# S5 input stored raw by ScalarE, its norm factor applied after the reordering

## The chip, the cores and the metric

One Trainium2 chip, all 8 cores. Each core computes 128 of 1024 output positions. The metric is the device time of the slowest core in microseconds (us).

## What is computed

A two-layer trunk over 16 meta tokens and 1024 positions, 1024 channels. The first layer normalises its input and projects it once into q, k, v, a gate, the S5 input `u` and an S5 gate. Only the part that the change touches:

```python
def _rmsnorm(x, g):
    xf = x.astype(jnp.float32)
    r = lax.rsqrt(jnp.mean(xf * xf, axis=-1, keepdims=True) + EPS)
    return (xf * r).astype(x.dtype) * g
# even layer
z = _rmsnorm(h, norm_g) @ w_in
q, k, v, g_sb, u, g_ssm = jnp.split(z, [...], axis=-1)
y = jax.nn.gelu(_s5_scan(u, ...))          # diagonal state space over positions
y = y * jax.nn.sigmoid(y @ w_glu + b_glu)
y_ssm = y * jax.nn.silu(g_ssm)
```

`r` is one number per position and so commutes with the projection: the kernel multiplies it in after the product. The second layer is a sliding-window attention between an input and an output projection.

## The kernel before

A float32 product is made of three matmuls: each weight tile is split by ScalarE into a rounded high part (`round_tile`, L213) and by VectorE or GpSimd into the rest (`rest_tile`, L220). A weight tile (128x1024) is loaded by SP into a stage slot (`send_tiles`, L199), in the order of `TILES`. A stage slot is free when its former tile's rest is done. A split slot (`SLOTS0`, `SLOTS1`) is free when TensorE has used its former tile. The order of work on each engine is written out by hand.

`input_stage` (to 129.4 us) is one block; the next begins when all engines are through. TensorE's order: the chunks `("u", t, c)` of four u tiles by three chunks of 352 positions, between them `("ms", j)` (matmuls of `ones` by diagonals of 1/rms, which lay the factor out over all partitions), then the gates `gs0` to `gs3`, `gb0` to `gb3`, transposes `w1` behind each `gb`, the 16 products `v` of the S5, and `z`. The results go through a ring of 8 PSUM banks: entry n waits until entry n-8 is emptied.

VectorE empties the u chunks (`keep_u`), times the factor `m.rinv`, into `uT`. ScalarE issues the DMA that stores a finished u tile in DRAM (L593). GpSimd reads it back reordered into `m.uj` (`move_u`, L506): once for tiles 0 to 2, once for tile 3. VectorE builds the S5 matrices between: `turn_inputs` (6 wide operations each call) to `ba_ready`, on which `w1` waits; then a loop over the eight gates with `scale_gate`, `rest_tile` and `turn_outputs`; then `bbd` from `bb`, signalled by `bb_kept`. ScalarE may empty a `v` bank only after `bb_kept`: the `v` results go to the place where `bb` was.

The last stage (`odd_stage`) ends with the output tiles `oo0` to `oo7`, in pairs: `begin_out(i)` needs both tiles of pair i and `m1_lo_done`; between the first and second of them stands `weigh(3)`; `end_out(i)` closes. VectorE makes their rests in `rest_to`.

Of the kernel before, what the change touches and what calls it, by code (L numbers as in the profile page):

```python
# [29 lines left out]
P = 128  # L30
# [51 lines left out]
NSPLIT = (3, 7)  # L82
SLOTS1 = [0, 1, 2, 3, 4, 5, 6, 0] + [3, 4] + [5, 6, 0, 1, 3, 4] * 3 + [5, 6, 0, 1, 7, 8]
# [94 lines left out]
def assign_slots(m):  # L178

    first = NT0 + NREADY  # L180
    m.stage_of = [i % NSTAGE[0] if i < first else (i - first + NSTAGE[0]) % NSTAGE[1] for i in range(len(TILES))]
    m.split_of = [(SLOTS0 + SLOTS1)[i] for i in range(len(TILES))]
    m.stage_prev, m.split_prev = ([max((t for t in range(i) if of[t] == of[i]), default=None) for i in range(len(TILES))]
                                  for of in (m.stage_of, m.split_of))
# [187 lines left out]
def input_stage(nc, m, a, area):  # L372
# [14 lines left out]
    def block_rows(t):  # L387
# [15 lines left out]
    dcol = area.take("d_col", G)  # L403
    ar, ai = aneg, m.p["ai"]
# [7 lines left out]
    ones_set = m.sem("ones_set")  # L412
# [4 lines left out]
    u_moved, dt_ready, c_copied, ba_ready, ca_ready, uq_done, w3_moved, b_used = (  # L417
        m.sem(x) for x in ("u_moved", "dt_ready", "c_copied", "ba_ready", "ca_ready", "uq_done",
# [11 lines left out]
    for key in order:  # L430
        plan.add(key, {"ms": "roots", "u": "dve", "gs": "dve", "gb": "dve"}.get(key[0], "act"))
# [7 lines left out]
    u_parts, z_parts, bb_kept = m.sem("u_parts"), m.sem("z_parts"), m.sem("bb_kept")  # L439

    with nc.Block() as block:  # L441
        @block.sync
        def _(sp):
            sp.dma_start(m.par, a["params"]).then_inc(params, 16)

            def piece(i):
                sp.dma_start(xr[i], a["x_cols"][i]).then_inc(x_loaded[i], 16)

            def row(t):
                if t >= NROW:  # L450
                    sp.wait_ge(row_squared, t - NROW + 1)
                sp.dma_start(xrow[t % NROW][0:block_rows(t)],
                             a["x_rows"][P * t:P * t + block_rows(t)]).then_inc(x_row_loaded[t % NROW], 16)

            piece(0)
            send_tiles(m, sp, 1)
            piece(1)
            send_tiles(m, sp, 2)
            piece(2)
            piece(3)  # L460
            send_tiles(m, sp, 3)
            row(0)
            row(1)
            row(2)
            row(3)
            piece(4)
            piece(5)
            send_tiles(m, sp, 4)
            row(4)
            row(5)  # L470
            sp.dma_start(braw, a["b_states"]).then_inc(b_loaded, 16)
            sp.dma_start(craw, a["c_states"]).then_inc(c_loaded, 16)
            sp.dma_start(dcol[0:GC], a["d_cols"]).then_inc(d_loaded, 16)

            send_tiles(m, sp, 5)
            for t in range(6, NBLK):
                row(t)
            send_tiles(m, sp, last_tile + 2)
            sp.wait_ge(u_moved, 16 * 2 * TC)

        @block.gpsimd
        def _(pool):
# [18 lines left out]
            def move_u(t0, t1):  # L501

                for t in range(t0, t1):
                    pool.wait_ge(u_saved[t], 16)
                for j in range(TC):
                    pool.dma_start(m.uj[GC * j:GC * j + GC, 8 * t0:8 * t1, :],  # L506
                                 u_dram[t0:t1].rearrange("t (g c) j s -> j c (t g) s", c=GC)[j]).then_inc(u_moved, 16)
# [9 lines left out]
        def _(act):  # L517
# [24 lines left out]
            def keep_factor(j):  # L542
                n = index["ms", j]
                w = min(3 * P, LT - 3 * P * j)
                ring.wait_filled(act, n)
                act.activation(m.rinv[:, 3 * P * j:3 * P * j + w], ring.bank(n)[:, 0:w], ACT.Copy,
                               scale=-1.0).then_inc(ring.emptied["roots"], 1)
# [13 lines left out]
            x_high(5)  # L561
            keep_factor(0)
# [3 lines left out]
            take_roots(1)  # L566
            round_tile(m, act, TILE["u3"])
            keep_factor(1)
            square_row(6)
            round_tile(m, act, TILE["gs0"])  # L570
            square_row(7)
            square_row(8)
            take_roots(2)
            round_tile(m, act, TILE["gs1"])
            keep_factor(2)
            act.wait_ge(c_loaded, 16)
# [6 lines left out]
            for key in act_order:  # L583
# [3 lines left out]
                if key[0] == "u":  # L587
                    _, t, c = key
                    if t == NU and c == 0:
                        round_tile(m, act, TILE["gs2"])  # L590
                    if c == NCHUNK - 1:
                        ring.wait_emptied(act, n)
                        act.dma_start(u_dram[t], uT[t % NU]).then_inc(u_saved[t], 16)  # L593
                elif key[0] in ("gs", "gb"):
                    g, i = (4, key[1]) if key[0] == "gs" else (0, key[1])
                    if TILE["gs0"] + 3 + (i if g else i + 4) <= TILE["v1"]:
                        round_tile(m, act, TILE["gs0"] + 3 + (i if g else i + 4))
# [23 lines left out]
        def _(pe):  # L621
# [7 lines left out]
            for key in order:  # L629
                n = index[key]  # L630
                if key[0] == "ms":
                    ring.wait_free(pe, n)
                    for t in range(3 * key[1], 3 * key[1] + 3):
                        pe.wait_ge(laid, t + 1)
                        w, o = block_rows(t), P * (t % 3)
                        last = nc.tensor.matmul(ring.bank(n)[:, o:o + w], m.ones[0:w], diagonal[t % 3][0:w, 0:w], start=True,
                                                stop=True, skip_group_check=True)
# [21 lines left out]
                elif key[0] == "v":  # L659
                    g2 = key[1]  # L660
                    if g2 == 0:
                        pe.wait_ge(u_moved, 16 * 2 * TC)
# [22 lines left out]
        def _(dve):  # L685
# [33 lines left out]
            def invert(j):  # L719
                v = m.rrow[:, 3 * j:3 * j + 3]  # L720
                dve.wait_ge(consts, 7)
                dve.wait_ge(rooted, j + 1)
                dve.reciprocal(v, v).then_inc(inverted, 1)
                dve.wait_ge(inverted, j + 1)
                for t in range(3 * j, 3 * j + 3):
                    if t == 3 * j and j >= 1:
                        ring.wait_filled(dve, index["ms", j - 1])
                    w = block_rows(t)
                    dve.tensor_scalar(diagonal[t % 3][0:w, 0:w], m.ident[0:w, 0:w], m.rrow[0:w, t:t + 1], None,
                                      ALU.mult).then_inc(laid, 1)  # L730
# [18 lines left out]
            def keep_u(t, c):  # L749
                n = index["u", t, c]  # L750
                if c == 0 and t >= NU:
                    dve.wait_ge(u_saved[t - NU], 16)
                ring.wait_emptied(dve, index["ms", c])
                ring.wait_filled(dve, n)
                z = ring.bank(n)[:, 0:CHUNK].rearrange("p (c j) -> p c j", j=TC)
                w = m.rinv[:, CHUNK * c:CHUNK * (c + 1)].rearrange("p (c j) -> p c j", j=TC)
                s0 = META // TC + CHUNK * c // TC
                out = uT[t % NU].rearrange("p j c -> p c j")
                if c < NCHUNK - 1:
                    tt(out[:, s0:s0 + CHUNK // TC], z, w, ALU.mult).then_inc(ring.emptied["dve"], 1)  # L760
                else:

                    n0 = (CHUNK - 2 * META) // TC
                    mc = META // TC
                    tt(out[:, s0:s0 + n0], z[:, 0:n0], w[:, 0:n0], ALU.mult).then_inc(u_parts, 1)
                    tt(out[:, NSEQ:NCH], z[:, n0:n0 + mc], w[:, n0:n0 + mc], ALU.mult).then_inc(u_parts, 1)
                    dve.wait_ge(u_parts, 2 * (t + 1))
                    tt(out[:, 0:mc], z[:, n0 + mc:n0 + 2 * mc], w[:, n0 + mc:n0 + 2 * mc],
                       ALU.mult).then_inc(ring.emptied["dve"], 1)

            def scale_gate(key):
                n = index[key]
                ring.wait_filled(dve, n)
# [37 lines left out]
            keep_u(0, 0)  # L811
            keep_u(1, 0)
# [13 lines left out]
            keep_u(0, 1)  # L826
            keep_u(1, 1)
            keep_u(2, 0)
            keep_u(2, 1)
# [41 lines left out]
            keep_u(0, 2)  # L871
            keep_u(1, 2)
            rest_tile(m, dve, TILE["gs1"])
            keep_u(2, 2)
            turn_inputs(0, 2)
            keep_u(3, 0)
            keep_u(3, 1)
            rest_tile(m, dve, TILE["gs2"])
            keep_u(3, 2)
            turn_inputs(2, 3)  # L880
            turn_inputs(5, 2)
            dve.nop().then_inc(ba_ready, 1)
            gates = [("gs", i) for i in range(4)] + [("gb", i) for i in range(4)]
            for i, key in enumerate(gates):
                rest = TILE["gs0"] + 3 + i
# [3 lines left out]
                if i == 1:  # L889
                    dve.wait_ge(c_copied, 2)  # L890
                if i % 2:
                    turn_outputs(i, 2)
            for r in range(2):
                dve.wait_ge(u_saved[r + 1], 16)
                c.link(dve.memset(bbd[r], 0.0))
                for e in range(2):
                    half = slice(NST * e, NST * e + NST)
                    ins = dve.tensor_copy(bbd[r][half, :, ODD * e:ODD * e + GC], bb[r][half])
            ins.then_inc(bb_kept, 1)
            dve.nop().then_inc(ca_ready, 1)  # L900
            dve.wait_ge(u_moved, 16 * 2 * TC)
# [705 lines left out]
def odd_stage(nc, m, a, area):  # L1607
# [130 lines left out]
    with nc.Block() as block:  # L1738
# [192 lines left out]
        def _(act):  # L1931
# [91 lines left out]
            pair_round(act, "oo", 3)  # L2023
            round_mix(1)
            for i in range(NPR):
# [31 lines left out]
        def _(dve):  # L2057
# [140 lines left out]
            maxima(2)  # L2198
            normalise(2)
# [5 lines left out]
            split_probs(2)  # L2205
            apply_gates(0)
            apply_gates(1)
            mix_rest(0)
            split_probs(3)
            apply_gates(2)  # L2210
            rest_to(TILE["oo6"])
            apply_gates(3)
            rest_to(TILE["oo7"])
            mix_rest(1)
# [76 lines left out]
```

## Time and profile before

| | us |
|---|---|
| time, median of 3 runs (444.5, 445.01, 478.72) | 445.01 |
| time of the profiled execution | 446.21 |
| its span, slowest core (core 2) | 444.5 |
| spans of the other cores | 440.6 to 444.2 |

On core 2 TensorE is busy 392.5 us (88%), VectorE 303.9 (68%), ScalarE 202.9 (46%), GpSimd 61.3 (14%). A share over the span hides that the input stage has another limit than its neighbours; it is read by stretches.

### The profile page before, as it was taken

To read this page: it belongs to the slowest core of one execution; us is meant where nothing else is said; L and a number is where in the kernel's file an instruction comes from. 1 tells how busy PE (TensorE), PEld (TensorE's weight loads), DVE (VectorE), ACT (ScalarE), POOL (GpSimd) and SP (SyncE) were. 2 spreads that over 40 slices of the span, in tenths; PEclk is the share of its full clock that TensorE was granted. 3 is DMA by queue.
4 is the path that set the end of the run, shared out by engine and by line. 5 is a ranking of instruction groups with operands and counts; after the bars stand their busy time and mean duration, and the time that the engine had idled before them with its cause. 6 is when DMAs were issued, how large, how long until landed. Compare 5 with 4: busy or idle time off the path is not lost. (4 is left out here: it accounts for less than half of the span.)

```text
span 444.5 us, 7977 instructions; the slowest of 8 cores (440.6 to 444.5 us)
## 1 busy us (share of the span) xinstructions
PE 392.5 (88%) x3167; PEld 359.9 (81%) x3167; DVE 303.9 (68%) x681; ACT 202.9 (46%) x387; POOL 61.3 (14%) x57
## 2 busy tenths in 40 slices
PE   0799996786779999899999999999997998899677
PEld 0799996785779999899997697566697998889367
DVE  6866879679649999533432045899965567968790
ACT  5764602254560320332423145686745567757820
POOL 1000004300131050024520100121200340000000
PEclk9999999689699999899999999899996999899869
DMA  7997268962027230012300005071200455843031
GB/s 176 332 324 237 97 194 140 209 152 77 0 26 80 99 96 2 0 49 66 124 2 1 0 1 190 1 262 54 96 1 1 153 181 207 300 156 96 0 96 47
DMA packets 16853, 48.08 MB, mean 108 GB/s; under 512 B 5504, under 2 KB 6016, under 8 KB 16672
## 3 DMA queue, kind: packets, MB, share of 16 engines
q1 hardware_dynamic: 15472, 43.24, 31.8%
q0 software_dynamic: 768, 2.16, 3.2%
q10 hardware_dynamic: 576, 2.16, 1.6%
q8 instruction: 25, 0.41, 0.4%
q14 instruction: 12, 0.10, 0.1%
HBM read 43.69 MB, written 2.69 MB: 104 GB/s over the span
## 5 line engine op out<-in xcount | busy, mean ns | idle before, releaser
L234 PE MATMUL wide<-x_hi,w_hi_a 128*128 128x352 f32 (+1 forms) x224 | 72.5, 324 | 19.9 <-DVE w_lo_a L220 19.9
L234 PE MATMUL wide<-x_lo,w_hi_a 128*128 128x352 f32 (+1 forms) x224 | 70.8, 316 | 0.0
L234 PE MATMUL wide<-x_hi,w_lo_a 128*128 128x352 f32 (+1 forms) x224 | 70.6, 315 | 0.0
L234 PEld LDWEIGHTS wide<-x_hi,w_hi_a 128*128 128x128 f32 x224 | 44.4, 198 | 20.3 <-issue 13.9
L220 POOL TENSOR_TENSOR w_lo_a<-w_raw,w_hi_a 128x1024 fp32r<-128x1024 f32 x13 | 33.7, 2595 | 118.2 <-ACT w_hi_a L213 118.2
L213 ACT ACTIVATE w_hi_a<-w_raw 128x1024 fp32r<-128x1024 f32 x32 | 33.4, 1051 | 32.5 <-PE bank L234 14.3
L234 PEld LDWEIGHTS wide<-x_lo,w_hi_a 128*128 128x128 f32 x224 | 44.5, 199 | 0.0
L234 PEld LDWEIGHTS wide<-x_hi,w_lo_a 128*128 128x128 f32 x224 | 44.4, 198 | 0.0
L1036 PE MATMUL wide<-w_hi_a,x_hi 128*128 128x256 f32 (+1 forms) x104 | 30.2, 290 | 4.5 <-PEq L441 2.5
L1036 PE MATMUL wide<-w_lo_a,x_hi 128*128 128x256 f32 (+1 forms) x104 | 30.1, 289 | 0.0
L1036 PE MATMUL wide<-w_hi_a,x_lo 128*128 128x256 f32 (+1 forms) x104 | 29.8, 287 | 0.0
L220 DVE TENSOR_TENSOR w_lo_a<-w_raw,w_hi_a 128x1024 fp32r<-128x1024 f32 x19 | 23.2, 1220 | 9.4 <-ACT w_hi_a L213 9.4
L1153 DVE TENSOR_TENSOR k_or_s<-wide,inverse_root 128x352 f32<-128x352 f32 x10 | 5.1, 523 | 33.0 <-PE wide L234 33.0
L1553 DVE TENSOR_TENSOR_SCAN stick<-stick,zero 128x896 f32<-128x896 f32 (+2 forms) x12 | 25.7, 2142 | 0.0
L1374 PE MATMUL wide<-k_or_s,ca 128*128 128x512 f32 (+2 forms) x48 | 23.7, 618 | 0.0
L1036 PEld LDWEIGHTS wide<-w_hi_a,x_hi 128*128 128x128 f32 (+1 forms) x104 | 19.6, 189 | 4.9 <-issue 2.7
L234 PE MATMUL bank<-x_hi,w_hi_a 128*128 128x352 f32 (+1 forms) x64 | 20.7, 323 | 2.1 <-DVE w_lo_a L220 2.1
L1153 DVE TENSOR_TENSOR k_or_s<-k_or_s,s_rows 128x848 f32<-128x848 f32 (+6 forms) x28 | 20.6, 734 | 1.0
L234 PE MATMUL bank<-x_lo,w_hi_a 128*128 128x352 f32 (+1 forms) x64 | 20.2, 316 | 0.0
L234 PE MATMUL bank<-x_hi,w_lo_a 128*128 128x352 f32 (+1 forms) x64 | 20.2, 315 | 0.0
L1036 PEld LDWEIGHTS wide<-w_hi_a,x_lo 128*128 128x128 f32 (+1 forms) x104 | 19.8, 191 | 0.1
L1036 PEld LDWEIGHTS wide<-w_lo_a,x_hi 128*128 128x128 f32 (+1 forms) x104 | 19.6, 189 | 0.0
(378 smaller groups left out, 1047.0 us busy)
## 6 DMA issues: line engine op xcount, KB each, us to landing
w_raw<-w_even SPq DMA_DIRECT2D x24, 512.0 KB, 4.2
x_ring<-w_odd SPq DMA_DIRECT2D x12, 512.0 KB, 3.9
ca<-x_rows SPq DMA_DIRECT2D x8, 512.0 KB, 10.7
w_raw<-w_odd SPq DMA_DIRECT2D x6, 512.0 KB, 3.9
x_ring<-wo_odd SPq DMA_DIRECT2D x5, 512.0 KB, 4.4
x_ring<-x_cols SPq DMA_DIRECT2D x3, 704.0 KB, 10.3
k_or_s<-x_cols SPq DMA_DIRECT2D x3, 704.0 KB, 13.3
w_raw<-wo_even SPq DMA_DIRECT2D x4, 512.0 KB, 5.5
```

The lines of the kernel that those rows point to most:

```text
L213: act.activation(m.split[m.split_of[i]][0], m.stage[m.stage_of[i]], ACT.Copy).then_inc(m.w_hi, 1)
L220: eng.tensor_tensor(lo, m.stage[m.stage_of[i]], hi.bitcast(F32), ALU.subtract).then_inc(lo_done(m, i)[0], 1)
L234: ins = nc.tensor.matmul(out, w[:, k], x[:, k, cols], start=(k == 0 and n == 0), stop=(k == KD - 1 and n == 2))
L1036: last = nc.tensor.matmul(out, x[:, k, cols], w[:, 0:2, k, :], start=(k == 0 and j == 0), stop=(k == KD - 1 and j == 2))
L1153: return dve.tensor_tensor(o, x, y, op)
L1374: nc.tensor.matmul(z[:, c], qd[:, i, :], m.kT[:, i // 3, c], start=True, stop=True, skip_group_check=True)
L1553: return dve.tensor_tensor_scan(back, back, zero.broadcast_to((P, n)), first, ALU.mult, ALU.add)
```

## The change

Four parts.

- ScalarE empties the u chunks with plain copies and issues the store of a tile right behind its last chunk. VectorE's 12 `keep_u` go. VectorE instead multiplies the reordered `m.uj` by the factor in two operations (`scale_u`): 24 groups by 132 after `gs3`, 8 groups by 132 after `gb1`. `v` waits for these.
- That needs the factor by position within a group of 8. Nine more small products of TensorE in `ms` make it, from nine more small VectorE operations (`picked`) and two reductions; ScalarE copies it in four operations (`rinv_j`).
- `gs0`, `gs1`, `gb0` and `gb1` are loaded into stage slots 4 and 5, whose space held pieces of x. Their loads leave earlier, and so do those behind them. `rest_tile(gs3)` moves ahead of `turn_inputs(5, 2)`, the later rests move one gate up, and `keep_inputs` (the `bbd` copies) moves from behind the gates to behind `gb1`.
- In the last stage two more split slots, and the rests of `oo0` to `oo5` placed earlier on VectorE; `oo7` is rounded after `round_mix(1)`.

```diff
-NSPLIT = (3, 7)
-SLOTS1 = [0, 1, 2, 3, 4, 5, 6, 0] + [3, 4] + [5, 6, 0, 1, 3, 4] * 3 + [5, 6, 0, 1, 7, 8]
+NSPLIT = (3, 9)
+SLOTS1 = [0, 1, 2, 3, 4, 5, 6, 7] + [3, 4] + [5, 6, 7, 8, 0, 1, 3, 4] * 2 + [5, 6, 7, 8, 0, 1, 9, 10]
...
+    for name, slot in (("gs0", 4), ("gs1", 5), ("gb0", 4), ("gb1", 5)):
+        m.stage_of[TILE[name]] = slot
...
+            sp.wait_ge(x_lo_done, NPIECE // 2)
+            send_tiles(m, sp, 6)
...
+            def keep_u(t, c):
...
+                if c < NCHUNK - 1:
+                    act.activation(out[:, s0:s0 + CHUNK // TC], z, ACT.Copy).then_inc(ring.emptied["u"], 1)
...
+                    ring.wait_emptied(act, n)
+                    act.dma_start(u_dram[t], uT[t % NU]).then_inc(u_saved[t], 16)
...
+                        last = nc.tensor.matmul(ring.bank(n)[:, o:o + w8], picked[t % 3][0:w].rearrange("p j c -> p (j c)"),
+                                                eights[0:w, 0:w8], start=True, stop=True, skip_group_check=True)
...
-                    if g2 == 0:
-                        pe.wait_ge(u_moved, 16 * 2 * TC)
+                    if g2 in (0, 4 * NU):
+                        pe.wait_ge(u_scaled, 1 if g2 == 0 else 2)
...
+            def scale_u(part, lo, hi):
+                dve.wait_ge(u_moved[part], 16 * TC)
+                dve.wait_ge(factors, 4)
+                ring.wait_emptied(dve, index["ms", 2])
+                tt(m.uj[:, lo:hi], m.uj[:, lo:hi], bc(rinv_j, 1, hi - lo), ALU.mult).then_inc(u_scaled, 1)
...
+                if i == 3:
+                    scale_u(0, 0, 8 * NU)
+                elif i == 5:
+                    scale_u(1, 8 * NU, G)
+                    keep_inputs()
...
             normalise(1)
             split_probs(0)
             maxima(2)
+            rest_to(TILE["oo1"])
...
             split_probs(2)
+            rest_to(TILE["oo2"])
...
             split_probs(3)
+            rest_to(TILE["oo3"])
             apply_gates(2)
-            rest_to(TILE["oo6"])
+            rest_to(TILE["oo5"])
             apply_gates(3)
+            mix_rest(1)
             rest_to(TILE["oo7"])
-            mix_rest(1)
```

## Rows read from the trace of the kernel before

**Rows 1.** Busy time by stretch of the input stage: length, engines (instructions), clock, DMA, GB/s.
```profile
13.76:73.58 59.82, 59.38 (x378) 58.80 (x378) 46.98 (x134) 29.87 (x52) 4.85 (x8) 1.00 0.71 215
73.58:79.72 6.14, 0.01 (x2) 0.00 (x1) 5.92 (x10) 1.16 (x2) 0.00 (x0) 0.85 1.04 230
79.72:113.46 33.74, 25.66 (x216) 24.54 (x216) 26.70 (x44) 11.56 (x22) 4.17 (x8) 0.85 0.56 130
113.46:129.44 15.98, 13.12 (x128) 12.89 (x128) 5.67 (x32) 10.09 (x25) 3.55 (x2) 0.83 0.00 1
```

**Rows 2.** Timeline of VectorE, input stage: start, us, operation, idle before.
```profile
76.72 1.29 DVE L689 TENSOR_TENSOR k_or_s<-k_or_s,x_ring 128x512 f32<-128x512 f32 x2
78.16 0.38 DVE L689 TENSOR_TENSOR mix<-bank,inverse_root 128x208 f32<-128x208 f32 x1
...
89.40 1.22 DVE L220 TENSOR_TENSOR w_lo_a<-w_raw,w_hi_a 128x1024 fp32r<-128x1024 f32 x1 [4.11 <-ACT w_hi_a L213]
...
106.25 0.37 DVE L689 TENSOR_TENSOR mix<-wide,inverse_root 128x208 f32<-128x208 f32 x1
...
110.58 0.70 DVE L895 MEMSET s_rows<- 128x768 f32 x1 [0.23 <-DVE ca L689]
```

**Rows 3.** Groups by form of VectorE, 8 to 130 us: count, busy, mean ns, idle.
```profile
L220 DVE TENSOR_TENSOR w_lo_a<-w_raw,w_hi_a 128x1024 fp32r<-128x1024 f32 x14 | 17.1, 1221 | 9.4 <-ACT w_hi_a L213 9.4
...
L689 DVE TENSOR_TENSOR ca<-ca,a_powers 128x512 f32<-128x512 f32 x8 | 5.5, 683 | 0.0
L689 DVE TENSOR_TENSOR s_rows<-wide,inverse_root 128x352 f32<-128x352 f32 x6 | 4.4, 811 | 0.9 <-ACT inverse_root L546 0.9
...
L729 DVE TENSOR_SCALAR ca<-ident,inverse_root_rows 128x128 f32<-128x128 f32 x8 | 1.8, 283 | 0.1
...
L1153 DVE TENSOR_TENSOR s_rows<-k_or_s,a_powers 128x848 f32<-128x848 f32 x1 | 1.0, 1042 | 0.3 <-PEq L441 0.3
```

**Rows 4.** Timeline of ScalarE, input stage.
```profile
36.57 0.49 ACT L546 ACTIVATE inverse_root<-wide 128x384 f32<-128x384 f32 x1 [2.46 <-PE wide L636]
...
65.60 1.06 ACT L213 ACTIVATE w_hi_a<-w_raw 128x1024 fp32r<-128x1024 f32 x1 [10.62 <-PE bank L234]
...
88.32 1.06 ACT L213 ACTIVATE w_hi_a<-w_raw 128x1024 fp32r<-128x1024 f32 x1 [7.96 <-DMA w_raw<-w_even]
...
113.46 0.39 ACT L608 ACTIVATE k_or_s<-bank 128x264 f32<-128x264 f32 x1 [5.64 <-DVE uT L898]
```

**Rows 5.** Timeline of GpSimd: issues of the two reordering moves.
```profile
66.56 4.85 POOL L506 DMA_DIRECT2D v_or_u<-u_reorder  x8 [63.80 <-DMA u_reorder<-uT]
83.41 4.17 POOL L506 DMA_DIRECT2D v_or_u<-u_reorder  x8 [12.00 <-DMA u_reorder<-s_rows]
```

**Rows 6.** Line 506 alone: from issue to landing, both moves together.
```profile
DMA to landing us min/median/max: 5.8/6.6/16.2
```

**Rows 7.** Line 1759, products of one column: ns min/median/max, first and last start.
```profile
L1759 PE MATMUL bank<-ident,root_h x6: 166/230/250, 368.6 to 369.0; 128*128 128x1 f32 x4, 128*80 128x1 f32 x2
```

**Rows 8.** A stretch of the `v` products, columns as in group 1.
```profile
116.00:118.00 2.00, 2.00 (x22) 2.00 (x21) 1.79 (x15) 1.02 (x4) 0.00 (x0) 0.50 0.00 0
```

**Rows 9.** Timeline of VectorE near the end.
```profile
408.82 0.16 DVE L2161 TENSOR_TENSOR den<-den,sink_exp 128x4 f32<-128x4 f32 x1 [2.00 <-ACT sink_exp L1984]
...
418.11 1.39 DVE L2185 TENSOR_TENSOR mix<-mix,bank 64x512 f32<-64x512 f32 x2 [1.49 <-ACT mix L2018]
...
423.74 3.48 DVE L220 TENSOR_TENSOR w_lo_b<-x_ring,w_hi_b 128x1024 fp32r<-128x1024 f32 x3
```

**Rows 10.** Stretches near the end, columns as in group 1.
```profile
421.52:425.05 3.53, 0.00 (x1) 0.03 (x1) 3.53 (x5) 0.54 (x1) 0.00 (x0) 0.50 0.09 10
425.05:430.54 5.49, 5.49 (x24) 4.76 (x25) 5.49 (x5) 2.12 (x2) 0.00 (x0) 0.60 0.59 187
430.54:441.80 11.26, 11.23 (x96) 11.02 (x95) 3.02 (x5) 1.40 (x3) 0.00 (x0) 1.00 0.08 27
```

**Rows 11.** Timeline of ScalarE near the end: the rounding of `oo6`.
```profile
427.29 1.06 ACT L213 ACTIVATE split_x<-w_raw 128x1024 fp32r<-128x1024 f32 x1 [5.23 <-DMA w_raw<-wo_odd]
```

More of the change, by code:

```diff
@@ L403, in input_stage @@
     dcol = area.take("d_col", G)
+    picked = [m.vc0[:, GG + P * i:GG + P * (i + 1)].rearrange("p (j c) -> p j c", j=TC) for i in range(3)]
+    of_eight, eights = m.vc0[:, GG + 3 * P:GG + 3 * P + TC], m.vc0[:, GG + 3 * P + TC:GG + 3 * P + TC + P // TC]
+    rinv_j = m.vc0[:, 3 * GG:3 * GG + NCH]
     ar, ai = aneg, m.p["ai"]
@@ L411, in input_stage @@
     consts, zi_sem, steps = (m.sem(x) for x in ("consts", "zeroed", "steps"))
-    ones_set = m.sem("ones_set")
+    u_moved = [m.sem("u_moved") for _ in range(2)]
+    ones_set, factors = m.sem("ones_set"), m.sem("factors")
     x_row_loaded = [m.sem("x_row_loaded") for _ in range(NROW)]
@@ L416, in input_stage @@
     u_saved = [m.sem("u_saved") for _ in range(4)]
-    u_moved, dt_ready, c_copied, ba_ready, ca_ready, uq_done, w3_moved, b_used = (
-        m.sem(x) for x in ("u_moved", "dt_ready", "c_copied", "ba_ready", "ca_ready", "uq_done",
+    dt_ready, c_copied, ba_ready, ca_ready, uq_done, w3_moved, b_used = (
+        m.sem(x) for x in ("dt_ready", "c_copied", "ba_ready", "ca_ready", "uq_done",
                            "w3_moved", "b_used"))
@@ L430, in input_stage @@
     for key in order:
-        plan.add(key, {"ms": "roots", "u": "dve", "gs": "dve", "gb": "dve"}.get(key[0], "act"))
+        plan.add(key, {"ms": "roots", "u": "u", "gs": "dve", "gb": "dve"}.get(key[0], "act"))
     ring = m.ring(m.banks, plan)
@@ L438, in input_stage @@
     last_tile = TILE["v1"]
-    u_parts, z_parts, bb_kept = m.sem("u_parts"), m.sem("z_parts"), m.sem("bb_kept")
+    z_parts, bb_kept, u_scaled, u_kept = m.sem("z_parts"), m.sem("bb_kept"), m.sem("u_scaled"), m.sem("u_kept")
     with nc.Block() as block:
@@ L473, in _ @@
             sp.dma_start(dcol[0:GC], a["d_cols"]).then_inc(d_loaded, 16)
-            send_tiles(m, sp, 5)
             for t in range(6, NBLK):
@@ L478, in _ @@
             send_tiles(m, sp, last_tile + 2)
-            sp.wait_ge(u_moved, 16 * 2 * TC)
+            for part in u_moved:
+                sp.wait_ge(part, 16 * TC)
         @block.gpsimd
@@ L506, in move_u @@
                     pool.dma_start(m.uj[GC * j:GC * j + GC, 8 * t0:8 * t1, :],
-                                 u_dram[t0:t1].rearrange("t (g c) j s -> j c (t g) s", c=GC)[j]).then_inc(u_moved, 16)
+                                 u_dram[t0:t1].rearrange("t (g c) j s -> j c (t g) s", c=GC)[j]).then_inc(u_moved[t0 // NU], 16)
             move_u(0, NU)
@@ L546, in keep_factor @@
                 act.activation(m.rinv[:, 3 * P * j:3 * P * j + w], ring.bank(n)[:, 0:w], ACT.Copy,
-                               scale=-1.0).then_inc(ring.emptied["roots"], 1)
+                               scale=-1.0).then_inc(factors, 1)
+                c, o = 3 * P // TC, META // TC
+                k = min(c, NCH - o - c * j)
+                act.activation(rinv_j[:, o + c * j:o + c * j + k], ring.bank(n)[:, 3 * P:3 * P + k], ACT.Copy).then_inc(
+                    ring.emptied["roots"] if j < 2 else factors, 1)
+                if j == 2:
+                    act.activation(rinv_j[:, 0:o], ring.bank(n)[:, 3 * P + k:3 * P + k + o], ACT.Copy).then_inc(
+                        ring.emptied["roots"], 1)
+            def keep_u(t, c):
+                n = index["u", t, c]
+                if c == 0 and t >= NU:
+                    act.wait_ge(u_saved[t - NU], 16)
+                ring.wait_filled(act, n)
+                z = ring.bank(n)[:, 0:CHUNK].rearrange("p (c j) -> p c j", j=TC)
+                s0 = META // TC + CHUNK * c // TC
+                out = uT[t % NU].rearrange("p j c -> p c j")
+                if c < NCHUNK - 1:
+                    act.activation(out[:, s0:s0 + CHUNK // TC], z, ACT.Copy).then_inc(ring.emptied["u"], 1)
+                else:
+                    n0, mc = (CHUNK - 2 * META) // TC, META // TC
+                    act.activation(out[:, s0:s0 + n0], z[:, 0:n0], ACT.Copy).then_inc(u_kept, 1)
+                    act.activation(out[:, NSEQ:NCH], z[:, n0:n0 + mc], ACT.Copy).then_inc(u_kept, 1)
+                    act.activation(out[:, 0:mc], z[:, n0 + mc:n0 + 2 * mc], ACT.Copy).then_inc(ring.emptied["u"], 1)
+                    act.wait_ge(u_kept, 2 * (t + 1))
+                    ring.wait_emptied(act, n)
+                    act.dma_start(u_dram[t], uT[t % NU]).then_inc(u_saved[t], 16)
             act.wait_ge(ones_set, 1)
@@ L561, in _ @@
             x_high(5)
+            keep_u(0, 0)
+            keep_u(1, 0)
+            keep_u(0, 1)
             keep_factor(0)
@@ L566, in _ @@
             take_roots(1)
+            keep_u(1, 1)
+            keep_u(2, 0)
+            keep_u(2, 1)
             round_tile(m, act, TILE["u3"])
@@ L569, in _ @@
             square_row(6)
+            keep_u(0, 2)
             round_tile(m, act, TILE["gs0"])
@@ L573, in _ @@
             take_roots(2)
+            keep_u(1, 2)
             round_tile(m, act, TILE["gs1"])
             keep_factor(2)
+            keep_u(2, 2)
             act.wait_ge(c_loaded, 16)
@@ L588, in _ @@
                     _, t, c = key
-                    if t == NU and c == 0:
+                    if t < NU:
+                        continue
+                    keep_u(t, c)
+                    if c == NCHUNK - 1:
                         round_tile(m, act, TILE["gs2"])
-                    if c == NCHUNK - 1:
-                        ring.wait_emptied(act, n)
-                        act.dma_start(u_dram[t], uT[t % NU]).then_inc(u_saved[t], 16)
+                        round_tile(m, act, TILE["gs3"])
                 elif key[0] in ("gs", "gb"):
                     g, i = (4, key[1]) if key[0] == "gs" else (0, key[1])
-                    if TILE["gs0"] + 3 + (i if g else i + 4) <= TILE["v1"]:
-                        round_tile(m, act, TILE["gs0"] + 3 + (i if g else i + 4))
+                    if TILE["gs0"] + 4 + (i if g else i + 4) <= TILE["v1"]:
+                        round_tile(m, act, TILE["gs0"] + 4 + (i if g else i + 4))
                     ring.wait_emptied(act, n)
@@ L633, in _ @@
                     for t in range(3 * key[1], 3 * key[1] + 3):
-                        pe.wait_ge(laid, t + 1)
+                        pe.wait_ge(laid, 2 * (t + 1))
                         w, o = block_rows(t), P * (t % 3)
-                        last = nc.tensor.matmul(ring.bank(n)[:, o:o + w], m.ones[0:w], diagonal[t % 3][0:w, 0:w], start=True,
-                                                stop=True, skip_group_check=True)
+                        nc.tensor.matmul(ring.bank(n)[:, o:o + w], m.ones[0:w], diagonal[t % 3][0:w, 0:w], start=True,
+                                         stop=True, skip_group_check=True)
+                        o, w8 = 3 * P + P // TC * (t % 3), w // TC
+                        last = nc.tensor.matmul(ring.bank(n)[:, o:o + w8], picked[t % 3][0:w].rearrange("p j c -> p (j c)"),
+                                                eights[0:w, 0:w8], start=True, stop=True, skip_group_check=True)
                     last.then_inc(ring.filled, 1)
@@ L721, in invert @@
                 dve.wait_ge(consts, 7)
+                if j == 0:
+                    every = m.ident.rearrange("p (k j) -> p k j", j=TC)
+                    dve.tensor_reduce(of_eight, every.rearrange("p k j -> p j k"), AX_X, ALU.add)
+                    c.link(dve.tensor_reduce(eights, every, AX_X, ALU.add))
                 dve.wait_ge(rooted, j + 1)
@@ L729, in invert @@
                     dve.tensor_scalar(diagonal[t % 3][0:w, 0:w], m.ident[0:w, 0:w], m.rrow[0:w, t:t + 1], None,
+                                      ALU.mult).then_inc(laid, 1)
+                    dve.tensor_scalar(picked[t % 3][0:w], bc(of_eight[0:w], 2, GC), m.rrow[0:w, t:t + 1], None,
                                       ALU.mult).then_inc(laid, 1)
@@ L747, in prepare_radius @@
                     c.link(tt(m.ap[:, l + 1, 0], s2, s3, ALU.subtract))
[L749 to L769, printed above, removed]
             def scale_gate(key):
                 n = index[key]
+                ring.wait_emptied(dve, index["ms", 2])
                 ring.wait_filled(dve, n)
@@ L810, in _ @@
             x_low(5)
-            keep_u(0, 0)
-            keep_u(1, 0)
             invert(1)
@@ L825, in _ @@
             rest_tile(m, dve, TILE["u3"])
[L826 to L829, printed above, removed]
             tt(s3, ar, ar, ALU.mult)
@@ L869, in turn_outputs, with keep_inputs @@
                 turn(m.ca, lo, n, pr, pi, [m.ca[:, r, :, 0] for r in range(2)], t_out, (ALU.add, ALU.subtract))
-            keep_u(0, 2)
-            keep_u(1, 2)
             rest_tile(m, dve, TILE["gs1"])
-            keep_u(2, 2)
             turn_inputs(0, 2)
-            keep_u(3, 0)
-            keep_u(3, 1)
+            turn_inputs(2, 3)
             rest_tile(m, dve, TILE["gs2"])
-            keep_u(3, 2)
-            turn_inputs(2, 3)
+            rest_tile(m, dve, TILE["gs3"])
             turn_inputs(5, 2)
             dve.nop().then_inc(ba_ready, 1)
+            def scale_u(part, lo, hi):
+                dve.wait_ge(u_moved[part], 16 * TC)
+                dve.wait_ge(factors, 4)
+                ring.wait_emptied(dve, index["ms", 2])
+                tt(m.uj[:, lo:hi], m.uj[:, lo:hi], bc(rinv_j, 1, hi - lo), ALU.mult).then_inc(u_scaled, 1)
+            def keep_inputs():
+                for r in range(2):
+                    dve.wait_ge(u_saved[r + 1], 16)
+                    c.link(dve.memset(bbd[r], 0.0))
+                    for e in range(2):
+                        half = slice(NST * e, NST * e + NST)
+                        ins = dve.tensor_copy(bbd[r][half, :, ODD * e:ODD * e + GC], bb[r][half])
+                ins.then_inc(bb_kept, 1)
             gates = [("gs", i) for i in range(4)] + [("gb", i) for i in range(4)]
             for i, key in enumerate(gates):
-                rest = TILE["gs0"] + 3 + i
+                rest = TILE["gs0"] + 4 + i
                 scale_gate(key)
@@ L890, in _ @@
                     dve.wait_ge(c_copied, 2)
+                if i == 3:
[3 more added lines that the diff above has]
+                    keep_inputs()
                 if i % 2:
                     turn_outputs(i, 2)
[L893 to L899, printed above, removed]
             dve.nop().then_inc(ca_ready, 1)
-            dve.wait_ge(u_moved, 16 * 2 * TC)
+            dve.wait_ge(u_scaled, 2)
             dve.tensor_copy(m.uq, m.uj[:, :, NCH - NYC:NCH]).then_inc(uq_done, 1)
@@ L2022, in _ @@
             gates.wait_filled(act, gate_index["og", 1])
-            pair_round(act, "oo", 3)
+            round_tile(m, act, TILE["oo6"])
             round_mix(1)
+            round_tile(m, act, TILE["oo7"])
             for i in range(NPR):
```

## The prediction

> **What bounds the kernel now.** I read the page first: TensorE is busy 88% of the span, so wherever it runs without a gap an edit on another engine buys nothing. I then cut the input stage at TensorE's gaps. The reader is to see three limits [rows 1]. From 13.76 to 73.58 TensorE is full (59.38 of 59.82 us). From 73.58 to 79.72 it does nothing, VectorE works 5.92 of 6.14 us. From 79.72 to 113.46 VectorE is busy 26.70 of 33.74 us, and from 113.46 ScalarE and TensorE empty and make `v` and `z` to the end of the stage, 15.98 us. The timelines name the waits. The gap at 73.58 is the rest of `gs3`, which stands on VectorE behind the second `turn_inputs`, ending at 78.0, and the scaling of `gs0` [rows 2]. ScalarE takes its first `v` at 113.46 after 5.64 us of idling for VectorE's `bb_kept` [rows 4]. So from 73 us on, the path is VectorE's own order of work: what ends it is the `bbd` copies, 110.58 to 113.46. All engines cross the block's end together; what the input stage saves moves everything behind it forward unchanged.
>
> The same reading at the end: TensorE stands 3.53 us before `begin_out(0)`, at half clock, while VectorE is busy throughout, and then works 16.7 us without a break [rows 10]. It waits for the rests of `oo0` and `oo1`, whose group ends here with three more rests, 3.48 us [rows 9].
>
> **The change, part by part.**
>
> *The u chunks leave VectorE.* Eight of 352 columns at 811 ns, in sequence about 0.73 each (two rows' ends overlap), and four of 320 in three pieces at about 0.9 make 5.8 + 3.6 = 9.4 us [rows 3]. For ScalarE a 352-column copy lies between the 264-column one at 0.39 and the 384-column one at 0.49 [rows 4]; I take 0.47. Its output is strided, which no row of ScalarE shows; VectorE's rows with that stride and a PSUM source run at 811 ns, and I keep twice 0.47 as the upper end. 12 copies are 5.6 us, 11 at worst. They lie in ScalarE's slack: it waited 10.62 us before 65.60 and is busy half of the first stretch [rows 1, 4]. If that cover were gone, the rounding of `gs2` would be late next, and TensorE behind it.
>
> *What is added to VectorE before `ba_ready`.* Nine `picked` operations of 128x128, priced by the 283 ns row, in sequence about 0.2: 1.8 us; two reductions, about 0.5 as an estimate from the same row [rows 3]. They stand where VectorE waits for ScalarE, except three in `invert(2)`.
>
> *TensorE's nine products.* Two instructions each; six one-column instructions of line 1759 take 0.64 us from the first's start to the next work, so three products cost 0.6 and nine 1.8 us at most; from below, nothing, if they hide in the weight loads [rows 7]. I take 0.8 to the end of `gs2`, since 0.4 us of it falls where TensorE already waited for a diagonal. TensorE then ends `gs2` at 74.4 instead of 73.58.
>
> *`rest(gs3)` ahead of `turn_inputs(5, 2)`.* ScalarE can round `gs3` when TensorE has used `gs0`, by my addition at 69.3; VectorE makes its rest at 70.3 to 71.5. TensorE no longer stops at 74.4. VectorE without the u chunks has 2.4 us to spare before this rest, so it, not the sum of the removed work, sets the time: `turn_inputs(5, 2)`, 3.8 us, ends at 75.3 against 78.0. Of 9.4 us removed only 2.7 reach this point.
>
> *VectorE from there to the scaling of `gb2`*, on which ScalarE's emptying now hangs, as the banks of `w1` 4 to 7 and `v` stand behind it in ScalarE's order: seven scalings at 0.29, 2.0 (row of 0.37, less the overlap); six rests at 1.14 in sequence, 6.9; three `turn_outputs`, six operations of 512 columns at 0.6 in sequence and two links, 3.87 each, 11.6; the `bbd` copies 2.9 [rows 2, 3]; and the two `scale_u`. 512 columns take 683 ns and 848 take 1042: 1.07 ns a column. 24x132 = 3168 columns are 3.4 us and 1056 are 1.2: 4.6 [rows 3]. Sum 28.0, to 103.3. From below each column could cost half of that, 2.3 us less; from above, with a broadcast operand, the PSUM rate of 811 ns for 352 columns, 9.7 us for the pair, 5.1 more. I take the middle, since the operands are of the same kind.
>
> *The idle time in it.* Before, VectorE idled 4.11 us and 2.1 more for weight tiles that landed late; ScalarE waited 7.96 us for one [rows 2, 4]. The four early stage slots send `gb0` and `gb1` before 58 us, and `gb2` at 70, 11 us before it was. I charge 1.0 us for `v1`, whose rounding on ScalarE now stands behind the emptying of `gb0` and two `w1`. So `gb2` is scaled at 104.3. The store of u tile 2 leaves at 57 instead of 59.4 and its reordering move, issued from 66.56 and landing within 16.2, starts near 62.5 [rows 5, 6]: landed by 80 to 84, needed at 85.0. The second is issued by 86, lands in 6.6, needed at 96. Queued behind these two waits on VectorE are the gates, on which ScalarE and TensorE's banks hang.
>
> *The end of the stage.* ScalarE takes the first `v` at 107.0 instead of 113.46. But only two of the `v` can be made before `gb2`'s bank is free, where eight were before. TensorE idles before it and comes back at half clock, as the stretch at 116 shows with 0.50, four matmuls in 0.88 us [rows 8]. At 0.88 for five and 0.55 for nine, `v15` ends at 114.0 and its copy at 114.4, against 120.6: 6.2 us. `z` is as before. If the clock stays low for all fourteen, 104.4 + 12.3 = 116.7, and the gain is 3.5. I take 6.2.
>
> *The end of the kernel.* The rests of `oo0` and `oo1` move into 2.00 us of waiting (cost 0.2), that of `oo2` into 1.49 us (free), that of `oo3` behind `split_probs(3)` [rows 9]. `begin_out(0)` starts at 421.5 instead of 425.05. Rests of `oo6` and `oo7` now wait behind `mix_rest(1)`: with `weigh(3)` through at 427.0, `apply_gates(3)` 427.7, `m1` rounded 428.4, its rest 429.1, two rests to 431.4. TensorE is ready for `begin_out(3)` at 430.7, so 0.7 us of the 3.5 is given back: 2.8. If the half clock ends sooner, since TensorE has no gap, it is 3.5. `oo6`'s load, which ScalarE awaited 5.23 us, leaves 15 us sooner [rows 11]. I take 3.1.
>
> Sum: 6.2 + 3.1 = 9.3. The profiled execution took 446.21 (span 444.5), 1.2 above the median 445.01; 436.9 in its terms, 435.7 against the median.
>
> **A rule against it.** GpSimd issued the first move while VectorE ran tensor operations between buffers in SBUF, at 528 to 730 ns an issue [rows 6]. The Trainium skill, SBUF — State Buffer, section "SBUF: two separate sides", says that a DMA issued by GpSimd has its descriptors written through a port that VectorE holds for the whole of certain operations. By that rule, if `turn_inputs` held it, each issue would end with an operation. As a mechanism of this kernel: the longest operation in the way is about 0.95 us, 8 are 7.6 against 4.85 [rows 5], and the move would land 2.8 later, 86.8 at worst against 85.0: gain 7.5 and 437.5. The rows show issues shorter than that. Chance 0.03, with the second rival.
>
> **The rivals.**
> - *The low clock stays, or small waits of ScalarE add up* (its order now holds u chunks, roundings and two DMA issues in a row): 3.5 + 2.8 = 6.3, 438.7. For it: the clock of 0.50 over 5 us after each long stop. Against: before, it came back within 5 us. Chance 0.22, the rule's included.
> - *VectorE gains nothing*: `scale_u` at the PSUM rate and 1 us of waits eat the stage's 6.2; only the end is left: 442. For it: no row shows that broadcast. Chance 0.12.
> - *The u move arrives late, slower than before.* VectorE stands at the second `scale_u` for `u_moved[1]`, and gates, `v` and `z` behind it. Each us past 96 costs one; it cancels the whole gain 9.3 us later, landing at 105.3. The store of u tile 3 queued 14.5 us behind the first move before; a second such queue would do it, 446 to 455. Against: before, both moves had landed when `v` began at 103.1. Chance 0.06.
> - *Better*: VectorE finds no wait and the full clock at the end: 10.5 to 13, about 433. Chance 0.08.
>
> **How the numbers follow.** My forecast, 9.3 us with 433.5 to 438, has 0.52. A measurement can tell about 2%, that is 436.1. Of the forecast's 0.52 I put 0.40 under it; with the better case 0.48 faster. Within 2%: 0.12 + 0.22 + 0.12 = 0.46. Slower 0.06. The range 432 to 443 takes in all but the last and the far tails, some 0.12.
>
> **What would show it.** TensorE without a gap from 13.8 to 80. First `v` copy near 107, `v15` near 114, the block's end near 123. Two `scale_u` of 3.4 and 1.2 us without a wait before them. TensorE's gap before `begin_out(0)` gone. Wrong would be: a wait for the move before `scale_u`, rests that wait for ScalarE before 73 us, or ScalarE copies of 0.8 us.

## The result and the profile after

The time went from 445.07 us (median of 4 runs, 444.5 to 478.72) to 437.95 us (median of 4, 437.95 to 438.77). The ratio is 0.9848, 95% interval 0.9833 to 0.9862: 1.5% faster, under the 2% that counts as a difference here, and outside its own interval of no change. The run at 478.72 is a disturbed one and takes no part in the ratio. 437.95 lies within the stated 432 to 443 and 2.25 above the stated 435.7.

The slowest core is now core 0 with a span of 436.2 us; before it was core 2 with 444.5. Line numbers below are those of the changed kernel: L222 is `rest_tile`, L215 `round_tile`, L736 the two-operand operations of VectorE, L573 and L576 to L578 ScalarE's `keep_u`, L683 the nine added products.

Busy time by stretch of the input stage, core 0 after, columns as in [rows 1]:

```profile
13.76:75.10 61.34, 60.70 (x397) 60.40 (x396) 45.12 (x131) 39.69 (x77) 4.86 (x8) 1.00 0.85 237
75.10:79.72 4.62, 4.62 (x43) 4.61 (x43) 4.41 (x8) 1.71 (x3) 0.00 (x0) 1.00 0.97 203
79.72:107.89 28.17, 17.98 (x151) 17.09 (x151) 26.57 (x40) 9.83 (x19) 4.18 (x8) 0.81 0.37 106
107.89:124.01 16.12, 13.84 (x158) 13.58 (x154) 7.17 (x35) 10.52 (x26) 3.51 (x2) 0.90 0.01 2
```

Four things differ from [rows 1]. The stretch in which TensorE stood still before 79.72 is now full (4.62 of 4.62 us). ScalarE's part of the first stretch grew from 29.87 to 39.69 us. VectorE is still the busy engine to 107.89, 26.57 of 28.17 us, where it idled 7.0 of 33.7 us before. And TensorE works only 17.98 of 28.17 us there: the limit moved to an earlier end, it did not change hands.

The timeline of VectorE after, from the end of `turn_inputs` to `gb2`'s scaling:

```profile
69.67 2.50 DVE L222 TENSOR_TENSOR w_lo_a<-w_raw,w_hi_a 128x1024 fp32r<-128x1024 f32 x2 [2.46 <-ACT w_hi_a L215]
...
76.13 0.38 DVE L736 TENSOR_TENSOR mix<-bank,inverse_root 128x208 f32<-128x208 f32 x1 [0.21 <-DVE k_or_s L736]
...
85.81 3.45 DVE L736 TENSOR_TENSOR v_or_u<-v_or_u,s_query 128x3168 f32<-128x3168 f32 x1
...
95.77 1.23 DVE L222 TENSOR_TENSOR w_lo_a<-w_raw,w_hi_a 128x1024 fp32r<-128x1024 f32 x1 [0.94 <-ACT w_hi_a L215]
96.92 1.25 DVE L736 TENSOR_TENSOR v_or_u<-v_or_u,s_query 128x1056 f32<-128x1056 f32 x1
...
105.02 0.66 DVE L736 TENSOR_TENSOR mix<-wide,inverse_root 128x208 f32<-128x208 f32 x2
```

It answers to [rows 2]. The rests of `gs2` and `gs3` stand together at 69.67, after 2.46 us of waiting for ScalarE. The two `scale_u` (3.45 and 1.25 us) have no wait in front of them. From there to 105.02 the one wait of VectorE for a rounded tile is 0.94 us; the 4.11 us one is gone. ScalarE itself still waits 4.57 us for a load before it rounds a tile at 89.68, and VectorE's rest of that tile, at 93.33, has no wait for it.

The timeline of ScalarE and of TensorE after:

```profile
107.89 0.41 ACT L652 ACTIVATE k_or_s<-bank 128x264 f32<-128x264 f32 x1
...
114.83 0.39 ACT L652 ACTIVATE k_or_s<-bank 128x264 f32<-128x264 f32 x1
```

```profile
93.56 0.66 PE L669 MATMUL wide<-ident,k_or_s 128*128 128x128 f32 x2 [5.41 <-DVE mix L736]
...
105.54 0.94 PE L715 MATMUL wide<-v_or_u,x_ring 128*64 128x132 f32 x6 [4.79 <-DVE mix L736]
...
124.20 0.36 PE L1071 MATMUL wide<-w_hi_a,x_hi 128*128 128x256 f32 x1 [2.47 <-PEq L447]
```

The two lines of ScalarE are its first and its last copy of a `v`. The first is at 107.89 instead of 113.46 [rows 4]. TensorE stands still twice for a scaled gate, 5.41 us for the bank of `gb0` and 4.79 us for that of `gb2`. The next stage begins at 124.20.

Near the end TensorE's wait of 3.53 us before `begin_out(0)` is 0.53, and a new wait of 2.28 us stands before `begin_out(3)`:

```profile
416.26 0.36 PE L1805 MATMUL wide<-w_hi_b,mix_hi 128*128 128x256 f32 x1 [0.53 <-DVE mix_lo L2226]
...
425.78 0.47 PE L1805 MATMUL wide<-split_x,mix_hi 128*128 128x256 f32 x2 [2.28 <-DVE split_x L222]
```

**Where the time went, core by core.** The core with the longest span changed, and the two cores had not been alike before. These numbers are read from each core's own timeline, in one execution before and one after: the start of TensorE's first product after the input stage; the time from there to VectorE's first `mix_rest` (`mix_lo`); the time from there to VectorE's last copy of output rows.

| core | stage end, before | after | middle, before | after | end part, before | after |
|---|---|---|---|---|---|---|
| 0 | 126.92 | 124.20 | 290.01 | 291.22 | 21.91 | 18.13 |
| 1 | 127.02 | 124.15 | 290.73 | 291.19 | 21.71 | 18.12 |
| 2 | 129.59 | 122.53 | 290.61 | 291.34 | 21.61 | 18.14 |
| 3 | 126.80 | 123.37 | 290.00 | 291.27 | 21.94 | 18.13 |
| 4 | 126.99 | 122.27 | 292.53 | 291.37 | 21.98 | 18.11 |
| 5 | 126.89 | 122.28 | 290.03 | 290.56 | 21.97 | 18.12 |
| 6 | 125.54 | 122.33 | 290.60 | 290.57 | 21.75 | 18.13 |
| 7 | 126.72 | 122.45 | 289.51 | 291.02 | 21.95 | 18.14 |

The means are 127.06 and 122.95 (saved 4.1), 290.5 and 291.1 (lost 0.6), 21.85 and 18.13 (saved 3.7). That is 7.2 us, and the mean of the eight spans fell by 7.3, from 442.1 to 434.8. The profiled executions differ by 446.21 - 437.95 = 8.26. The extra us is core 2: before, it left the input stage 2.7 us behind the median of the others.

That lag has two parts. The first stands in a row of ScalarE, its first copy of the factor (`inverse_root`). Core 2 makes it at 36.57 before [rows 4], the other cores between 34.82 and 35.56. So core 2 was 1.3 us behind their median ahead of every wait for the late weight tiles. After, the same lag lies on two other cores: core 0 and core 1 make this copy at 36.63 and 36.55, the rest between 35.17 and 36.09, core 2 at 35.57. The lag is made in TensorE's first products. On all cores they begin 0.29 us apart at first and 0.16 later. The slow pace ends at 15.7 to 17.4 us on most cores, but at 19.5 on core 2 before, and at 18.6 and 18.5 on cores 0 and 1 after. These rows are of core 2 before (L234 is a product's line there), two at the slow pace and two at the later one, and then the copy of the factor on core 0 after:

```profile
19.18 0.49 PE L234 MATMUL wide<-x_hi,w_hi_a 128*128 128x352 f32 x1
19.47 0.49 PE L234 MATMUL wide<-x_lo,w_hi_a 128*128 128x352 f32 x1
...
20.11 0.32 PE L234 MATMUL wide<-x_lo,w_hi_a 128*128 128x352 f32 x1
20.27 0.32 PE L234 MATMUL wide<-x_hi,w_lo_a 128*128 128x352 f32 x1
```

```profile
36.63 0.49 ACT L554 ACTIVATE inverse_root<-wide 128x384 f32<-128x384 f32 x1 [0.87 <-PE wide L683]
```

The granted clock reads 1.00 in stretches of 2 us from 14 us on, on every core, so why the slow pace lasts longer on some is open. In the four executions after, the longest span was that of core 0, of core 6, of cores 0 and 7, and of core 5, 436.2 to 437.0 us: the slowest core is another one from execution to execution, and its span hardly moves.

The second part comes from the late weight tiles. From the copy of the factor to the first `v`, core 2 took 76.89 us before and the others 74.95 to 76.26 (median 75.24). The sum of ScalarE's waits for tiles does not show which core loses: it was 13.0 us on core 2, of which 7.96 at once [rows 4], but also 11 on cores 1 and 3, which were not late. After, this way takes 71.24 to 71.38 us on all eight cores. So late tiles no longer set one core apart there, and the gain by core is 3.7 to 5.6 us, 4.3 on the mean.

### The profile page after: what moved, and what is told of

Read it like the earlier page. It is cut to its first block and busy times, and to the rows that moved or that the text cites. A ratio compares the mean times of both kernels' runs of the same rounds, so it can differ in the third digit from the quotient of the medians.

```text
span 436.2 us, 8029 instructions; the slowest of 8 cores (433.6 to 436.2 us)
## 1 busy us (share of the span) xinstructions
PE 391.0 (90%) x3185; PEld 359.4 (82%) x3185; DVE 303.3 (70%) x674; ACT 212.4 (49%) x411; POOL 60.5 (14%) x57
## 5 line engine op out<-in xcount | busy, mean ns | idle before, releaser
L236 PE MATMUL wide<-x_hi,w_hi_a 128*128 128x352 f32 (+1 forms) x224 | 72.0, 322 | 13.2 <-DVE w_lo_a L222 13.2
L222 POOL TENSOR_TENSOR w_lo_a<-w_raw,w_hi_a 128x1024 fp32r<-128x1024 f32 x13 | 32.8, 2532 | 120.3 <-ACT w_hi_a L215 120.3
L215 ACT ACTIVATE w_hi_a<-w_raw 128x1024 fp32r<-128x1024 f32 x25 | 26.1, 1053 | 12.9 <-DMA w_raw<-w_even 7.1
L1156 ACT ACTIVATE squares<-k_or_s 128x352 f32<-128x352 f32 x12 | 5.9, 494 | 28.7 <-DVE k_or_s L1188 28.6
L222 DVE TENSOR_TENSOR w_lo_b<-x_ring,w_hi_b 128x1024 fp32r<-128x1024 f32 x16 | 19.2, 1218 | 0.7 <-ACT w_hi_b L215 0.7
L236 PE MATMUL bank<-x_hi,w_lo_a 128*128 128x352 f32 (+1 forms) x64 | 19.5, 304 | 0.0
## 6 DMA issues: line engine op xcount, KB each, us to landing
k_or_s<-x_cols SPq DMA_DIRECT2D x3, 704.0 KB, 14.2
```

The lines of the kernel that those rows point to most:

```text
L215: act.activation(m.split[m.split_of[i]][0], m.stage[m.stage_of[i]], ACT.Copy).then_inc(m.w_hi, 1)
L222: eng.tensor_tensor(lo, m.stage[m.stage_of[i]], hi.bitcast(F32), ALU.subtract).then_inc(lo_done(m, i)[0], 1)
L236: ins = nc.tensor.matmul(out, w[:, k], x[:, k, cols], start=(k == 0 and n == 0), stop=(k == KD - 1 and n == 2))
L1156: act.activation(squares[u % 2][:, 0:w], dst, ACT.Square).then_inc(squared, 1)
```

## The experiments

No kernel beyond these two was run. What follows is read from the two traces; where it names a cause it is the one that the trace names as the releaser of a wait, and no run took that cause away to test it. How much of the gain belongs to which of the four parts is therefore argued and not shown. Not tried were the three runs that would separate the parts: the rests of the last stage moved alone, the early stage slots alone, and the ScalarE copies alone.

## Why the prediction was right or wrong

**The u chunks.** They left VectorE, and the cost fell in ScalarE's slack as forecast. The price on ScalarE was wrong: I took 0.47 us for a copy of 352 columns, and it takes 828 ns (six of them; groups by form of ScalarE, core 0, 8 to 130 us).

```profile
L573 ACT ACTIVATE s_rows<-wide 128x352 f32<-128x352 f32 x6 | 4.6, 828 | 4.5 <-PE wide L236 4.5
...
L652 ACT ACTIVATE k_or_s<-wide 128x264 f32<-128x264 f32 x12 | 4.4, 407 | 0.9 <-PE wide L715 0.5
```

In sequence the start-to-start distance is 0.60 to 0.64 us (40.57, 41.17, 41.81). The upper end I had kept, 0.94, is the one that it is near to, and VectorE's 811 ns for the same shapes [rows 3] was the better row. Here the harm stayed away: the group waited 4.5 us for TensorE. But the copies of the last u tile pushed the rounding of `gs2` back to 68.51, where it was at 65.60 on core 2 [rows 4], and VectorE waited 2.46 us for it before its rest at 69.67. So two of the listed signs of a wrong forecast came, "ScalarE copies of 0.8 us" and "rests that wait for ScalarE before 73 us". Neither reached the path, since the rounding of `gs3` right behind waits for TensorE until 69.86 in any case, and TensorE had no gap.

**The nine products** are the step that failed. I took 0.8 us up to the end of `gs2`, between nothing and 1.8, because part would hide behind a wait for a diagonal. The first `ms` of core 0 after:

```profile
35.19 0.38 PE L680 MATMUL wide<-ca,ones 128*128 128x128 f32 x2
35.41 0.29 PE L683 MATMUL wide<-s_query 128*128 128x16 f32 x2
35.55 0.47 PE L680 MATMUL wide<-ca,ones 128*128 128x128 f32 x2
35.86 0.29 PE L683 MATMUL wide<-s_query 128*128 128x16 f32 x2
36.00 0.47 PE L680 MATMUL wide<-ca,ones 128*128 128x128 f32 x2
36.30 0.29 PE L683 MATMUL wide<-s_query 128*128 128x16 f32 x2
36.45 0.41 PE L236 MATMUL bank<-x_hi,w_hi_a 128*128 128x352 f32 x1
```

From 35.19 to 36.45 is 1.26 us for what took 0.59 (35.70 to 36.29). The second `ms` is the same, the third went from 0.95 to 1.50, and the wait before it from 0.44 to 0.64 since VectorE had three more operations to do first. Together 0.67 + 0.68 + 0.55 + 0.2 = 2.1 us instead of 0.8, of which core 0 had 0.5 in hand as it reached the first `ms` at 35.19 instead of 35.70. So nothing hid, and six instructions for three products cost 0.67, near the 0.64 of the row that I had [rows 7]. The 0.8 did not follow from the terms that I gave either: 1.8 by that row less 0.4 for the wait is 1.4. This is on the path: ScalarE could round `gs3` only when TensorE had used `gs0`. The timeline of ScalarE after has that rounding:

```profile
69.86 1.06 ACT L215 ACTIVATE w_hi_a<-w_raw 128x1024 fp32r<-128x1024 f32 x1 [0.28 <-PE bank L236]
```

It was put at 69.3. VectorE's rests end at 72.1 instead of the forecast 71.5, `turn_inputs` at 75.9 instead of 75.3, `gb2` is scaled at 105.0 instead of 104.3 and the first `v` copied at 107.9 instead of 107.0. The whole shortfall at the stage's end is 0.8 us (124.0 against 123.2), and the products' 0.6 is the largest part.

**`rest(gs3)` first.** Right. TensorE ran from 13.2 to its wait at 88 without a stop but that before the third `ms`. VectorE stood in front of the two rests as forecast; the 2.46 us are for the rounding of `gs2`, and the rest of `gs3` could not start before 70.92, when its own rounding ended.

**VectorE from there to `gb2`.** Right in the sum: 75.9 to 105.0 is 29.1 us, against 28.0 and 1.0 of waiting. `scale_u` took 3.45 and 1.25 against 3.4 and 1.2, 1.09 ns a column over the long one for the 1.07 that was taken; the broadcast operand cost nothing extra. The rival *VectorE gains nothing* rested on there being no row with such an operand. But in the code of `turn` the multiplications of `turn_inputs` and `turn_outputs` (the 512-column rows of `ca` and `k_or_s`) already have two broadcast operands each, so its 0.12 was too much. The wait for `v1` was 0.94 against 1.0.

**The moves of u.** Right. GpSimd's timeline after:

```profile
61.41 4.86 POOL L514 DMA_DIRECT2D v_or_u<-u_reorder  x8 [58.64 <-DMA u_reorder<-uT]
81.51 4.18 POOL L514 DMA_DIRECT2D v_or_u<-u_reorder  x8 [15.24 <-DMA u_reorder<-s_rows]
```

The first starts 1.1 us before my 62.5 and the second by 86 as said. The store of u tile 3 still queues: issued at 68.08, landed by 81.51, 13.4 us. Line 514's own numbers have 531 to 732 ns an issue over both moves, the first of which fell wholly under `turn_inputs` of VectorE, and at most 14.2 us to landing:

```profile
L514 POOL DMA_DIRECT2D v_or_u<-u_reorder x16: 531/564/732, 61.4 to 85.2; - x16
...
DMA to landing us min/median/max: 2.6/5.3/14.2
```

So eight issues take 4.86 us, as before [rows 5], and nothing of the rule against the forecast appears. The Trainium skill, SBUF — State Buffer, section "SBUF: two separate sides", ties the lock that keeps GpSimd from writing descriptors to VectorE's 2-port modes. The operations here are of two tensor inputs, and the trace agrees in so far as none of the 16 issues took over 732 ns.

**`v` and `z`.** Right in its mechanism: two `v` came before `gb2`'s bank was free, and TensorE came back at half clock for about five more. (The terms of the forecast add up to 113.8 for the end of `v15`, not to the 114.0 that it gives.) The stretches of 2 us:

```profile
104.00:106.00 2.00, 0.46 (x4) 0.49 (x6) 1.97 (x5) 0.57 (x2) 0.00 (x0) 0.57 0.00 0
106.00:108.00 2.00, 2.00 (x22) 1.88 (x21) 2.00 (x4) 2.00 (x6) 0.00 (x0) 0.50 0.04 8
108.00:110.00 2.00, 2.00 (x22) 2.00 (x21) 1.82 (x4) 1.79 (x7) 0.00 (x0) 0.50 0.00 0
110.00:112.00 2.00, 2.00 (x30) 2.00 (x28) 1.79 (x14) 1.12 (x3) 0.00 (x0) 0.73 0.00 0
112.00:114.00 2.00, 2.00 (x40) 2.00 (x39) 1.76 (x16) 1.68 (x6) 0.00 (x0) 1.00 0.00 0
```

The last `v` was copied at 114.83 to 115.2 (forecast 114.4). From there to the next stage is 9 us as before. The rival in which the clock stays low did not come about.

**The base.** The forecast measured the stage's gain on core 2, 129.4 to 123.2. Between the slowest core before and the slowest after, the gain is 129.59 - 124.20 = 5.4, not 6.2, which is the shortfall of 0.8 from above once more; on one and the same core the gain is 2.7 to 7.1. The two cores compare fairly, since both reached the copy of the factor late, at 36.57 and 36.63. Core 2 itself got more than forecast, 7.1, because its start was not slow this time. That says nothing of the change, and the slow start came back on cores 0 and 1.

**The middle.** I carried the gain to the end unchanged. On the mean it lost 0.6 us, and by the slowest cores 0.6 too (290.61 to 291.22). This loss belongs to the change: all eight cores lose it in the same three steps, 0.17 to 0.21 us each, 0.57 in all. What single cores lose or gain beyond it, from 0.9 lost to 1.7 gained, cancels on the mean. On core 0 VectorE is ahead of its former self by 2.07 us at 372.22, 1.90 at 376.75, 1.69 at 394.48 and 1.51 at 404.04:

```profile
374.48 1.23 DVE L222 TENSOR_TENSOR w_lo_b<-x_ring,w_hi_b 128x1024 fp32r<-128x1024 f32 x1 [0.25 <-ACT w_hi_b L215]
...
394.48 0.18 DVE L2198 RECIPROCAL den<-den 128x4 f32<-128x4 f32 x1 [0.24 <-DVE den L2197]
...
404.04 0.16 DVE L2197 TENSOR_TENSOR den<-den,sink_exp 128x4 f32<-128x4 f32 x1
```

The third step is the forecast 0.2: the two rests before `normalise(2)` fill the wait of 2.00 us [rows 9] and run a little over it. The first two are a wait for a rounding and one behind VectorE's own addition, neither of which stood there before; they were not in the sum, and what in the change makes them is open.

**The end of the kernel.** Better than forecast, 3.7 on the mean (3.5 by the slowest cores) for 2.8 to 3.5. `begin_out(0)` starts 0.8 us behind `mix_lo` instead of 4.85. The half clock, by which I priced the lower value, is not what decides. TensorE of core 0 had the full clock here and waited 2.28 us before `begin_out(3)`; cores 2, 3 and 4, at a granted clock of 0.50 and 0.51 from 414 to 416 us, came to the same place with a wait of 1.5; all eight cores need 18.11 to 18.14 us from `mix_lo` to the last copy. What sets it is VectorE:

```profile
420.09 1.21 DVE L222 TENSOR_TENSOR w_lo_a<-w_raw,w_hi_a 128x1024 fp32r<-128x1024 f32 x1
421.33 0.68 DVE L2221 TENSOR_TENSOR mix<-mix,bank 64x512 f32<-64x512 f32 x1
422.72 0.69 DVE L2226 TENSOR_TENSOR mix_lo<-mix,mix_hi 128x512 fp32r<-128x512 f32 x1 [0.70 <-ACT mix_hi L2038]
423.33 1.22 DVE L222 TENSOR_TENSOR split_x<-w_raw,split_x 128x1024 fp32r<-128x1024 f32 x1
424.46 1.22 DVE L222 TENSOR_TENSOR split_x<-x_ring,split_x 128x1024 fp32r<-128x1024 f32 x1
```

`apply_gates(3)` starts right behind the rest of `oo5`, not behind `weigh(3)` as I had it, so VectorE runs from `mix_lo` to the rest of `oo7` with 0.70 us of waiting, and TensorE's speed is hidden. It is the limit that I had as a detail (0.7 us given back). TensorE waits up to 2.28 us for it. But VectorE is through 10.3 us behind the start of `mix_lo`, where I had 11.2 (420.2 to 431.4), and so less of the gain is given back.

**The sum.** Forecast 6.2 + 0 + 3.1 = 9.3; the slowest cores show 5.4 - 0.6 + 3.5 = 8.3. The forecast against the median stood at 435.7 and the median is 437.95, 2.25 off: 1.0 by this sum, and 1.2 because I laid the difference between the profiled execution and the median (446.21 and 445.01) on the result as well. The profiled execution after took 437.95, the same as the median, so the 1.2 did not recur; what made it in the one execution before is open. The errors partly cancel, and that is luck: 0.4 too little for the end of the kernel made up for some of the 0.8 too much for the stage and the 0.6 left out of the middle. Without it the time would be about 438.4, still in the wide range. What the forecast said about a difference over 2% (0.48) against one within it (0.46) was undecided, and it fell just on the side of the second.

## What to carry to other kernels

Work that is taken off the limiting engine shortens the kernel by how much earlier its next dependence is met: of 9.4 us taken from VectorE 2.1 arrived at `ba_ready` (78.0 on core 2 before, 75.9 on core 0 after), because a rest waits for a rounding that waits for TensorE until 69.86. Small products that are added where TensorE is full cost it time and did not hide, here 0.22 us for a product of 16 columns in two instructions. Before a saving is carried from the slowest core to the time, the stage must be read on all cores, from a point that they share: here 1.3 us of the slowest core's lag was there before the changed work began, and came back on other cores.

## What the runs showed that was not expected

- ScalarE copies 352 columns from PSUM to an output with a stride in 828 ns, and 264 columns to one without in 407 ns. A contiguous 384-column copy took 0.49 us [rows 4], so the strided output is the likely reason; no run separates it. VectorE's operation of the same shape took 811.
- All eight cores take the last 18.1 us within 0.03 us of each other, though three of them ran the start of it at half clock; before they differed by 0.4 us.
- The store of u tile 3 took 13.4 us to land behind the eight moves, as it did before (14.5), though the moves began 5 us sooner. It never reached the path.
